# Raw gate rows out of the first block, and modulation's bias ahead of its second piece

## The diff under test

The gate's projected row is copied from PSUM to `xg` as it is. Its taps and its sigmoid are done at the head of `prepare`, by way of `bb`. The four bias matmuls stand in front of the second piece and no longer behind the fourth; the last matmul of the pieces closes the sum. A semaphore is merged with another.

```diff
@@ begin
-        y = sb("lr_y", [P, 3, TOK])
+        y = sb("lr_y", [P, 2, TOK])
...
@@ begin, ScalarE
-                act.wait_ge(ready, 1)
+                act.wait_ge(dve_step, READY)
...
-                act.wait_ge(cv, 3)
-                act.activation(xg[:, :], y[:, 2, CTX:TOK], ACT.Sigmoid)
+                act.wait_ge(mm, 3)
+                act.activation(xg[:, :], lr[2][0][:, 0:SEQ], ACT.Copy)
@@ begin, VectorE
-                for j in range(3):
+                for j in range(2):
...
-                    for part, (a, n) in enumerate(PARTS[0:1] if j == 2 else PARTS):
+                    for part, (a, n) in enumerate(PARTS):
@@ begin, TensorE
                 for i in range(PIECES):
+                    if i == 1:
+                        pe.wait_ge(small, 32)
+                        for n in range(NF):
+                            pe.matmul(ps[2 * H * n:2 * H * n + 2 * H, :], ones[:, :], bias[:, n * 512:n * 512 + 512], start=False, stop=False)
                     pe.wait_ge(w_loaded[i], 16)
                     for k in range(KP):
                         for n in range(NF):
-                            pe.matmul(ps[2 * H * n:2 * H * n + 2 * H, :], lhs[:, i * KP + k, :], w[:, i, n, k, :], start=(i + k == 0), stop=False)
-                pe.wait_ge(small, 32)
-                for n in range(NF):
-                    last = pe.matmul(ps[2 * H * n:2 * H * n + 2 * H, :], ones[:, :], bias[:, n * 512:n * 512 + 512], start=False, stop=True)
+                            last = pe.matmul(ps[2 * H * n:2 * H * n + 2 * H, :], lhs[:, i * KP + k, :], w[:, i, n, k, :], start=(i + k == 0), stop=(i * KP + k == KT - 1))
                 last.then_inc(mod_s, 1)
@@ prepare, ScalarE
                 act_o.start(act)
+                act.wait_ge(gate_rows, 1)
+                act.activation(g["xg"][:, :], bb[:, 0:SEQ], ACT.Sigmoid)
@@ prepare, VectorE
                 dve_o.start(dve)
+                raw, rows, tap = g["xg"], bb[:, 0:SEQ], lambda q: g["chan"][:, 22 + q:23 + q]
+                dve.tensor_scalar(rows, raw[:, :], tap(1), None, ALU.mult)
+                dve.drain()
+                dve.scalar_tensor_tensor(out=rows[:, 1:SEQ], in0=raw[:, 0:SEQ - 1], scalar=tap(0), in1=rows[:, 1:SEQ], op0=ALU.mult, op1=ALU.add)
+                dve.drain()
+                dve.scalar_tensor_tensor(out=rows[:, 0:SEQ - 1], in0=raw[:, 1:SEQ], scalar=tap(2), in1=rows[:, 0:SEQ - 1], op0=ALU.mult, op1=ALU.add)
+                dve.drain().then_inc(gate_rows, 1)
                 dve.memset(reset[:, :, :, :], 1.0)
```

More of the change, by code:

```diff
@@ L137, in begin @@
         act_step, dve_step, normed, turned, raw_s = (sem(f"bg_{n}") for n in ("act_step", "dve_step", "normed", "turned", "raw"))
-        SIG, SUMS, ROOTS, LHS, MEANS = 1, 2, 3, 1, 2
-        mod_s, rows_s, cols_s, ready = sem("bg_mod"), sem("bg_rows"), sem("bg_cols"), sem("bg_ready")
+        SIG, SUMS, ROOTS, LHS, MEANS, READY = 1, 2, 3, 1, 2, 3
+        mod_s, rows_s, cols_s = sem("bg_mod"), sem("bg_rows"), sem("bg_cols")
         lat_s, ctx_s, mm, cv = sem("bg_lat"), sem("bg_ctx"), sem("lr_mm"), sem("lr_conv")
@@ L211, in _ @@
                 dve.scalar_tensor_tensor(out=mod[:, KT:2 * KT, :], in0=mod[:, KT:2 * KT, :], scalar=1.0, in1=gain, op0=ALU.add, op1=ALU.mult)
-                dve.drain().then_inc(ready, 1)
+                dve.drain().then_inc(dve_step, 1)
                 dve.wait_ge(raw_s, NT)
@@ L303, in prepare @@
         stored = [sem("pr_st0"), sem("pr_st1")]
-        vstored = sem("pr_vst")
+        vstored, gate_rows = sem("pr_vst"), sem("pr_gate_rows")
         hT, heads = g["hT"], g["mask"]("heads")
```

## What the kernel has to compute

```python
sh1, sc1, ... = split(silu(c) @ ada_w + ada_b)            # the same for c_ctx
p_ctx = modulate(rmsnorm(h_ctx, gain), csh1, csc1) @ w_in # 256 tokens
p_lat = modulate(rmsnorm(h_lat, gain), sh1, sc1) @ w_in   # 512 tokens
rw = short_conv(p[..., D_POOL:D_POOL + D_CONV], conv_w)   # 3 taps along the tokens
r, k, v, xw, xa, xg = split(rw)    # xw, xa, xg: 128 channels each, the low-rank rows
g = sigmoid(xg) @ g2               # the gate, for the 512 latent tokens only
w = f(tanh(xw) @ w2); a = sigmoid(a0 + xa @ a2)
```

## The kernel as it stood

| | |
|---|---|
| median of 3 runs | 1485.61 us (1485.45 to 1486.75) |
| profiled execution, its time / its span | 1487.52 us / 1485.7 us |
| TensorE busy | 1315.9 us (89%) |
| VectorE busy | 620.3 us (42%) |
| ScalarE busy | 573.7 us (39%) |
| mean granted TensorE clock | 0.949 |

### Profiler output for the unedited kernel

One profiled execution on the slowest core, in us unless ns is written; L12 is line 12 of the kernel. 1 busy time (PEld: TensorE's weight loads), 2 busy tenths in 40 slices (PEclk: granted clock), 3 DMA queues, 4 the chain that ended last, 5 costly groups with the idle time before them and its releaser, 6 DMA issues. The chain is left out here.

```text
span 1485.7 us, 37527 instructions
## 1 busy us (share of the span) xinstructions
PE 1315.9 (89%) x16496; PEld 792.8 (53%) x16496; DVE 620.3 (42%) x969; ACT 573.7 (39%) x957; POOL 232.5 (16%) x180
## 2 busy tenths in 40 slices
PE   4899999999999999999999798999999739997881
PEld 2445555554888888888888333444435423332220
DVE  1357767674555545455543264232331241110004
ACT  4244455552656566556554450000002313332222
POOL 0011111220322333333330000000000001111100
PEclk9999999999999999999999799999999859998996
DMA  9205665645222222212210605535328278999985
GB/s 379 101 1 157 172 175 175 184 118 172 105 87 88 76 74 82 81 67 81 79 57 11 248 0 233 198 112 207 129 84 336 116 314 341 423 422 425 422 347 204
DMA packets 106187, 263.11 MB, mean 177 GB/s; under 512 B 22691, under 2 KB 72099, under 8 KB 92723
## 3 DMA queue, kind: packets, MB, share of 16 engines
q1 hardware_dynamic: 101428, 252.44, 45.6%
q0 software_dynamic: 4608, 8.40, 1.5%
HBM read 224.09 MB, written 45.11 MB: 181 GB/s over the span
## 5 line engine op out<-in xcount | busy, mean ns | idle before, releaser
L377 PE MATMUL pr_ps<-hT,pr_w 128*128 128x512 f32 x384 | 173.0, 604 | 4.4 <-DVEq L99 4.4
L958 DVE COPY_PREDICATED rc_T<-masks_sb,rc_ps 128x512 f32<-128x512 uint32 x96 | 65.3, 728 | 150.8 <-PE rc_ps L747 150.8
L377 PEld LDWEIGHTS pr_ps<-hT,pr_w 128*128 128x128 f32 x384 | 72.5, 192 | 95.8 <-issue 90.6
L1236 PE MATMUL mg_ps<-hT,mg_w 128*128 128x512 f32 x256 | 112.9, 600 | 2.7 <-PEq L1015 2.7
L1236 PEld LDWEIGHTS mg_ps<-hT,mg_w 128*128 128x128 f32 x256 | 49.1, 192 | 65.4 <-issue 65.4
L1249 ACT ACTIVATE mg_sig<-mg_ps 128x512 f32<-128x512 f32 x16 | 9.6, 597 | 180.8 <-PE mg_ps L1236 180.8
L1739 DVE TENSOR_TENSOR mg_w<-mg_w,ex_pgu 128x256 f32<-128x256 f32 x16 | 6.7, 422 | 173.2 <-ACT mg_w L1733 173.2
L747 PE MATMUL rc_ps<-rc_T,rc_Z 64*64 64x64 f32 x3840 | 73.4, 221 | 4.3 <-issue 3.2
L898 ACT ACTIVATE rc_G<-rc_ps 128x512 f32<-128x512 f32 x120 | 66.3, 599 | 21.3 <-PE rc_ps L747 20.8
L720 PE MATMUL rc_ps<-masks_sb,rc_T 128*128 128x128 f32 x480 | 67.9, 281 | 6.0 <-DVE rc_Tf L956 5.1
L487 POOL TENSOR_TENSOR pr_kd<-pr_rate,pool_space 128x768 f32<-128x768 f32 x16 | 29.0, 1814 | 273.1 <-DVE pr_kraw L529 273.1
(11 more groups left out here) (355 smaller groups left out, 2620.6 us busy)
## 6 DMA issues: line engine op xcount, KB each, us to landing
bonus_sb<-in_ada_w SPq DMA_DIRECT2D x16, 1024.0 KB, 7.1
mg_w<-in_w_merge SPq DMA_DIRECT2D x8, 1792.0 KB, 7.1
pr_w<-in_w_prep SPq DMA_DIRECT2D x8, 1664.0 KB, 9.9
kr_chunks<-pr_KR SPq DMA_DIRECT2D x16, 768.0 KB, 4.2
bk_chunks<-pr_BK SPq DMA_DIRECT2D x16, 768.0 KB, 6.6
rc_BK<-bk_chunks SPq DMA_DIRECT2D x24, 512.0 KB, 4.2
rc_KR<-kr_chunks SPq DMA_DIRECT2D x24, 512.0 KB, 4.2
rwkv_y<-in_w_experts SPq DMA_DIRECT2D x5, 2048.0 KB
```

Of the source, the lines that this page charges most:

```text
L377: last = pe.matmul(lat_bank[:, :], wv[:, j * KT + kt, :], hT[:, kt, lat], start=(kt == 0), stop=(kt == KT - 1))
L958: dve.copy_predicated(T[u][:, d, :, :, :].rearrange("p q b t -> p b q t"), level(int(s[1:]), d), by_side).then_inc(dve_s, 1)
L1236: last = pe.matmul(ps[u][j][:, :], w[:, u, w0 + k, :], rhs, start=(k == 0), stop=(k == n - 1))
```

## Forecast, written ahead of the run

The first block's chain of TensorE, VectorE and ScalarE was taken to bound preparation's start, after which TensorE runs without gaps. Savings of 1.0 + 2.9 + 1.5 + 0.6 = 6.0 us gave 1479.6 us, range 1476.8 to 1482.8.

## On the chip

New time over old: 0.9965, so close to no change.

The changed kernel took 1477.79 us in the median of 22 runs, against 1485.53 us of 22 runs of the kernel before. The ratio is 0.9965, 95% interval 0.9953 to 0.9976: 3.6 to 7.0 us of 1485.5 are gone. The two medians lie 7.7 us apart, a little more than that interval holds. Single runs of one kernel spread over about 15 us here, so the terms are read from the trace. The profiled execution has a span of 1477.9 us, after 1485.7.

What follows compares the result with a forecast made beforehand.

Steps and rivals of the forecast that it cites:

- The gate's taps and sigmoid, and the copy of `xa` behind them, leave the chain in front of preparation: End of first block: one ScalarE copy of about 0.60 us and 0.8 us remain, TensorE's gap about 1.5 us; 2.9 us saved.
- The moved taps and sigmoid are hidden in preparation: Head of preparation, where VectorE idles 11.65 us and ScalarE waits too: about 3 us more work there is hidden.
- The clock stays up in the shorter gap, or falls for a shorter time: Gap before preparation and its first tile: half clock cost about 2.5 us; 1.5 us of gain counted.
- The bias matmuls leave the path to ScalarE's copy of modulation's rows: First block: eight bias records, 1.06 us before the copy, run while TensorE waits for weights; about 1.0 us saved.
- A shorter half-clock stretch in the low-rank stage: First block: an earlier low-rank stage may shorten its own time at half clock; 0.6 us saved.
- strongest rival: Later stages: moved start shifts gaps against the clock, two more falls of 2.5 us each, 1486.7 us; chance of slower 0.03.

## Review

### Why the prediction came out right, and which terms were off

A time of 1479.6 us was forecast, range 1476.8 to 1482.8; 1477.79 us was measured, ratio 0.9965 (0.9953 to 0.9976). The main cause is TensorE's shorter gap, its idle time between the gate's projected rows and the first projection of preparation, and the granted clock, which fell to half in the long gap and stayed up in the short one. From the end of the gate's rows to ScalarE's first tap of k, its first work on preparation's projections, passed 17.53 us before (71.67 to 89.20) and 12.05 us after (71.02 to 83.07): 5.48 us of the 6.13 us by which that tap is earlier. With the gate's part of the change alone the stretch is 12.05 us as well, and the time ratio 0.9964 (0.9940 to 0.9988).

| kernel | gate rows end, us | gap, us | first 16 records, us | gate rows' end to first tap, us |
|---|---|---|---|---|
| before | 71.67 | 4.40 | 9.64 | 17.53 |
| the change | 71.02 | 1.43 | 7.13 | 12.05 |
| gate's part alone | 67.98 | 1.43 | 7.13 | 12.05 |
| bias's part alone | 69.35 | 4.43 | 8.83 | 16.75 |
| before, four filler matmuls in the gap | 72.53 | 4.40, filled | 7.13 | 15.02 |
| before, eight filler matmuls | 70.08 | 7.67, filled | 7.13 | 18.28 |

- **The gate's taps and sigmoid, and the copy of `xa` behind them, leave the chain in front of preparation, 2.9 us.** Right: the gap went from 4.40 to 1.43 us, 2.97 us. One ScalarE copy of 0.60 us and 0.8 us of leaving one block for the next are what is left.
- **The moved taps and sigmoid are hidden in preparation.** Right: they end at 74.90 us, while VectorE and ScalarE wait until 83 us or later for TensorE's first tile. VectorE's wait there shrank from 11.65 to 6.87 us, so its work did not become the limit.
- **The clock stays up in the shorter gap, or falls for a shorter time, 1.5 us.** Right mechanism, mis-sized: it gave 2.5 us (the first sixteen records took 9.64 us before and 7.13 after). The forecast hedged between the fall staying away and a shorter fall; it stayed away altogether, in the change and with the gate's part alone. With the gap kept at 4.40 us and filled with four matmuls, the first tile took 7.13 us too, so it is TensorE's idleness in the gap and not the late start that costs these 2.5 us. With the bias alone moved, whose gap of 4.43 us was not filled, the cost was 1.7 us (8.83 less 7.13): the clock was at half for about 3.4 us of that tile, and for about 5.1 us in the kernel before. So 1.7 to 2.5 us is what such a gap cost here, on top of its length.
- **The bias matmuls leave the path to ScalarE's copy of modulation's rows, 1.0 us.** Right locally: from the end of the last of the four pieces of modulation's product to that copy 1.05 us passed before and 0.07 after, and the copy starts 0.94 us earlier (38.27 to 37.33).
- **A shorter half-clock stretch in the low-rank stage, the three projections in front of the gap, 0.6 us.** This step failed in the profiled pair. Bias and stretch together were to give 1.6 us at the end of the gate's rows; they gave 0.65 (71.67 to 71.02). After the fourth piece the clock was still at half, where before it had come back at about 36.8 us, just ahead of the bias: the four matmuls that turn modulation's rows into columns took 1.12 us and not 0.66, so the low-rank stage started only 0.48 us earlier (40.40, 40.88 before). The stage itself took 30.62 us and not 30.79, 0.17 us for the 0.6 forecast. With the bias moved alone, these four matmuls took 0.66 us and the gate's rows ended 2.3 us earlier than before. What the bias is worth behind the copy thus differed with where the clock's falls lay in the execution; in time, the bias alone gave a ratio of 0.9984 (0.9963 to 1.0006), which does not settle it.

Gate and clock came 1.1 us larger than summed (5.5 for 4.4), bias and low-rank stretch 0.95 us smaller (0.65 for 1.6), so the sum of 6.0 came close to the 6.13 us of the trace partly by errors that cancel, which is luck.

The profiled pair differs by 7.8 us in span, more than those 6.13. The rest lies in later stages whose instructions are the same; at the start of the output projection the changed kernel leads by 6.8 us (1106.0 to 1099.2). In the groups by line, the output projection took 59.4 us before and 56.4 after:

```profile
L1340 PE MATMUL po_ps<-pl_w_box,merged 128*128 128x512 f32 x128 | 59.4, 620 | 2.8 <-PEq L1191 2.8
```

```profile
L1353 PE MATMUL po_ps<-pl_w_box,merged 128*128 128x512 f32 x128 | 56.4, 595 | 2.8 <-PEq L1204 2.8
```

These 3 us are the clock's as well. TensorE idles 2.8 us ahead of the output projection in both, but only in the kernel before did the clock fall there (windows over the stage's start, before, then after):

```profile
1098.00:1110.00 12.00, 9.16 (x17) 3.50 (x16) 1.96 (x3) 0.00 (x0) 0.00 (x0) 0.80 0.22 77
```

```profile
1098.00:1110.00 12.00, 10.76 (x25) 4.86 (x26) 2.36 (x4) 0.00 (x0) 0.00 (x0) 1.00 0.75 234
```

A part of them came back in the experts, where TensorE's wait for one set of weights grew from 1.3 to 3.4 us; before, then after, from the waits of TensorE (total, times, longest):

```profile
PE ex_pgu L1891 <- DMA pl_w_box<-in_w_experts: 1.3, 1, 1.3
```

```profile
PE ex_pgu L1904 <- DMA pl_w_box<-in_w_experts: 3.4, 1, 3.4
```

The 3 us of the output projection are not put down to the change: with the gate's part alone the stage took 59.4 us, with the bias's part alone 56.4, with four filler matmuls 56.4 and with eight 59.4. The forecast had named the opposite as its strongest rival, two more falls in later stages and about 1486.7 us; in the output projection this pair shows one fall fewer. Whether the start of the stage decides it or the execution was not tried.

### What to carry to other kernels

Look at what the slowest engine waits for at the border of two blocks: work on the other engines that is needed only later can be moved behind the border, into idle time that the next stage has anyway. An idle gap of TensorE can cost more than its length, since the clock may fall in it and the next stage then starts at half speed; here a gap of 1.43 us cost 1.43 in both kernels that had it, and one of 4.4 us, left unfilled, cost 6.1 to 6.9. In between it can go either way: the 2.8 us ahead of the output projection cost 3 us more in three of six profiles and nothing more in the other three. Read such a gain between two landmarks of the trace when the time of single runs spreads by 15 us.

### What the runs showed of the hardware

The same instructions do not meet the clock's falls at the same place in each execution. Up to the end of the gate's rows the kernel before and the two kernels with a filler behind those rows are alike (the two with a filler ran on two different chips), yet the rows end at 71.67, 72.53 and 70.08 us; the eight bias records took 1.06, 1.93 and 1.26 us in them. The Trainium skill ("TensorE: Matmul & The Clock Gate", Part 1, the HAM clock gate) says that the activity watch behind the clock runs freely and does not begin anew with a kernel; by that, the place of a fall varies from run to run, and these profiles agree.

A matmul of 128 by 512 in f32 stands in the trace as two records, whose starts lie 0.43 us apart at full clock. So eight of them took 7.03 us and not the 3.4 that one record each would give, and a filler of eight overran a gap of 4.4 us that four of them (3.60 us) fit into.
